# PEER's u rows as products of 512 columns, the halves added by VectorE, and half of the gated one-hot rows on GpSimd

**Profile.** One profiled execution on the slowest core, in us unless ns is written; L12 is line 12 of the kernel. 1 busy time (PEld: TensorE's weight loads), 2 busy tenths in 40 slices (PEclk: granted clock), 3 DMA queues, 4 the chain that ended last, 5 costly groups with the idle time before them and its releaser, 6 DMA issues. The chain is left out here.

```text
span 2577.8 us, 34290 instructions
## 1 busy us (share of the span) xinstructions
PE 2394.3 (93%) x13965; PEld 1589.4 (62%) x13965; DVE 1132.9 (44%) x2354; ACT 694.7 (27%) x1225; POOL 22.5 (1%) x38
## 2 busy tenths in 40 slices
PE   8999999989998888898988889899999999999997
PEld 6786768873222222222222247789998889788886
DVE  5657872130001110110000026268877774688885
ACT  2126663010000000000000013315454444454553
POOL 1000000000000000000000000000000000000000
PEclk9999999989999999989999988999999999999998
DMA  5365556519999999999999953207764447778773
GB/s 174 105 214 188 165 164 214 179 66 393 423 428 427 427 427 428 429 427 428 427 427 427 428 223 131 99 17 225 229 194 136 143 149 225 224 242 242 240 241 125
DMA packets 204940, 677.03 MB, mean 263 GB/s; under 512 B 14976, under 2 KB 137104, under 8 KB 180240
## 3 DMA queue, kind: packets, MB, share of 16 engines
q1 hardware_dynamic: 204816, 675.30, 71.0%
HBM read 657.40 MB, written 17.83 MB: 262 GB/s over the span
## 5 line engine op out<-in xcount | busy, mean ns | idle before, releaser
L990 PE MATMUL ps<-ring,tokens 128*34 128x512 f32 x1536 | 369.2, 635 | 31.4 <-DMA ring<-in_w_up 18.7
L570 PE MATMUL ps<-u,ring 128*128 128x272 f32 x1248 | 298.1, 395 | 1.1 <-DVE u L525 1.1
L990 PEld LDWEIGHTS ps<-ring,tokens 128*34 128x34 f32 x1536 | 92.5, 119 | 301.1 <-issue 241.4
L570 PEld LDWEIGHTS ps<-u,ring 128*128 128x128 f32 x1248 | 233.2, 190 | 51.3 <-issue 4.2
L1979 PE MATMUL ps<-m_hi,row_hi 128*128 128x256 f32 x1024 | 255.3, 287 | 1.8 <-ACT row_hi L2052 1.8
L1979 PE MATMUL ps<-m_lo,row_hi 128*128 128x256 f32 x1024 | 250.7, 283 | 0.0
L1161 DVE TENSOR_TENSOR hidden<-silu,ps 98x512 f32<-98x512 f32 x32 | 21.8, 682 | 505.4 <-PE ps L990 505.4
L1979 PEld LDWEIGHTS ps<-m_hi,row_hi 128*128 128x128 f32 x1024 | 195.9, 191 | 2.6 <-issue 1.9
L1979 PEld LDWEIGHTS ps<-m_lo,row_hi 128*128 128x128 f32 x1024 | 196.2, 192 | 0.0
L1838 DVE TENSOR_TENSOR row_lo<-u,row_hi 128x1024 fp32r<-128x1024 f32 x128 | 156.7, 1224 | 74.2 <-ACT row_hi L2052 73.8
L1838 DVE TENSOR_TENSOR row_lo<-rows,row_hi 128x1024 fp32r<-128x1024 f32 x128 | 156.4, 1224 | 62.7 <-ACT row_hi L2052 62.1
(11 more groups left out here) (386 smaller groups left out, 2979.8 us busy)
## 6 DMA issues: line engine op xcount, KB each, us to landing
ring<-in_w_gate SPq DMA_DIRECT2D x48, 2048.0 KB, 24.4
ring<-in_w_up SPq DMA_DIRECT2D x48, 2048.0 KB, 25.7
extra_early<-in_w_down SPq DMA_DIRECT2D x32, 2048.0 KB, 21.2
ring<-in_w_down SPq DMA_DIRECT2D x32, 2048.0 KB, 24.2
ring<-in_w_in SPq DMA_DIRECT2D x36, 1024.0 KB, 5.5
extra_early<-in_w_gate SPq DMA_DIRECT2D x16, 2048.0 KB, 24.7
extra_early<-in_w_up SPq DMA_DIRECT2D x16, 2048.0 KB, 25.7
rows<-in_peer_u SPq DMA_DIRECT2D x64, 512.0 KB, 3.6
```

The source lines that it names most:

```text
L570: last = pe.matmul(bank[:, 0:T], wt[:, k, c:c + P], src[:, k, :], start=k == 0, stop=k == kt - 1)
L990: last = pe.matmul(s.ps[HALF * j:HALF * j + CAP, 2 * c + u % 2, :], s.tokens[:, 2 * (u // 2) + k, :], rows[:, k, 1024 * c + 512 * j:1024 * ...
```

**Starting point.**

| what | value |
|---|---|
| time, median of 3 runs (lowest to highest) | 2577.44 us (2577.11 to 2580.03) |
| the profiled execution: its time, its span | 2580.09 us, 2577.8 us |
| TensorE matmuls busy | 2394.3 us (93%) |
| VectorE busy | 1132.9 us (44%) |
| ScalarE busy | 694.7 us (27%) |
| GpSimd busy | 22.5 us (1%) |
| the u rows' Gelu, first and last start | 1744.5 and 2196.5 us |
| `rest`, L1838, 128x1024 | 1224 ns each |
| `upper`, L2052, 128x1024 | 1057 ns each |
| Gelu, L2071, 128x256 | 384 ns each |
| copy of a group's product, L2047, 128x512 | 593 ns each |

**Task.**

```python
def peer_mixer(h, w_q, keys_1, keys_2, u_tab, v_tab):
    q = (hf @ w_q).reshape(t, PEER_HEADS, PEER_QUERY_DIM)
    s1 = jnp.einsum('thd,nd->thn', q[..., :half], keys_1)
    s2 = jnp.einsum('thd,nd->thn', q[..., half:], keys_2)
    v1, i1 = lax.top_k(s1, PEER_TOPK)
    v2, i2 = lax.top_k(s2, PEER_TOPK)
    ...
    experts = (e1 * PEER_N_KEYS + e2).reshape(t, PEER_HEADS * PEER_TOPK)
    gates = jax.nn.softmax(sc, axis=-1).reshape(t, PEER_HEADS * PEER_TOPK)
    ...
        a = jax.nn.gelu(jnp.einsum('td,ted->te', hb, u_tab[eb]), approximate=False)
        w = gb * a
        return jnp.einsum('te,ted->td', w, v_tab[eb])
```

**Modification.** The two parts of the tokens are placed side by side in one tile, `m2_pair`. The upper part of a `u` tile is multiplied by both in one product of 512 columns, so that a bank holds two halves: upper x upper, and upper x rest. The eight products of the rest of `u` go to the second half; seven of the eight wide products are placed before the wait for that rest, one behind it. ScalarE copies the second half to SBUF, VectorE adds the first half to it, and Gelu reads the sum from SBUF. GpSimd makes two of the four gated one-hot rows of each group, and the two quotas of VectorE's work a key and the cost booked for a group are lowered.

```diff
-LISTS_A_KEY = 1.5
-SPREAD_A_KEY = 2.0
+LISTS_A_KEY = 1.1
+SPREAD_A_KEY = 1.3
...
-                    for t in range(TOKENS):
+                    for t in range(TOKENS // 2):
                         k = TOKENS * g + t
                         dve.tensor_scalar(h1[:, t, :], s.iota[:, 0:KEYS], e1[:, k:k + 1], gate[:, k:k + 1],
                                           ALU.is_equal, ALU.mult)
...
-                    yield 1.5
+                    yield 1.0
+
+            def add_halves(i):
+                dve.wait_ge(halved, i + 1)
+                dve.tensor_tensor(s.two_sums[i % 2], s.ps[:, i % 2, 0:SEQ], s.two_sums[i % 2], ALU.add)\
+                   .then_inc(summed, 1)
...
                 rest(i)
+                if i:
+                    add_halves(i - 1)
                 room = min(room, 0.0) + (SPREAD_A_KEY if len(pace.listed) == BATCHES else LISTS_A_KEY)
             pace.key = KEYS - 1
             for _ in work:
                 pass
+            add_halves(KEYS - 1)
...
+        @block.gpsimd
+        def _(pool):
+            pool.wait_ge(turned_out, BATCHES * QT)
+            for g in range(groups):
+                if g >= 2:
+                    pool.wait_ge(product, g - 1)
+                h1 = hot_buffers(g)[0]
+                for t in range(TOKENS // 2, TOKENS):
+                    k = TOKENS * g + t
+                    last = pool.tensor_scalar(h1[:, t, :], s.iota[:, 0:KEYS], e1[:, k:k + 1], gate[:, k:k + 1],
+                                              ALU.is_equal, ALU.mult)
+                last.then_inc(hot_half, 1)
...
             def spread_weights(g):
                 pe.wait_ge(hot, g + 1)
+                pe.wait_ge(hot_half, g + 1)
...
             def u_products(i):
                 pe.wait_ge(hi_done, i + 1)
                 if i >= 2:
-                    pe.wait_ge(gelu, i - 1)
-                out, hi, lo = s.ps[:, i % 2, 0:SEQ], s.row_hi[:, i % 2, :], s.row_lo[:, i % 2, :]
-                for k in range(KT):
-                    for m in (s.m2_hi, s.m2_lo):
-                        pe.matmul(out, hi[:, P * k:P * k + P], m[:, k, :], start=k == 0 and m is s.m2_hi, stop=False)
+                    pe.wait_ge(summed, i - 1)
+                out, hi, lo = s.ps[:, i % 2, :], s.row_hi[:, i % 2, :], s.row_lo[:, i % 2, :]
+                both = lambda k: s.m2_pair[:, k, :, :].rearrange("p c t -> p (c t)")
+                for k in range(KT - 1):
+                    pe.matmul(out, hi[:, P * k:P * k + P], both(k), start=k == 0, stop=False)
                 pe.wait_ge(lo_done, i + 1)
                 for k in range(KT):
-                    last = pe.matmul(out, lo[:, P * k:P * k + P], s.m2_hi[:, k, :], start=False, stop=k == KT - 1)
+                    pe.matmul(out[:, SEQ:2 * SEQ], lo[:, P * k:P * k + P], s.m2_hi[:, k, :], start=False, stop=False)
+
+                last = pe.matmul(out, hi[:, P * (KT - 1):P * KT], both(KT - 1), start=False, stop=True)
                 last.then_inc(hidden, 1)
...
             for i in range(KEYS):
                 act.wait_ge(hidden, i + 1)
+                if i >= 2:
+                    act.wait_ge(gelu, i - 1)
+                act.activation(s.two_sums[i % 2], s.ps[:, i % 2, SEQ:2 * SEQ], ACT.Copy).then_inc(halved, 1)
+                upper(i + 2)
+                act.wait_ge(summed, i + 1)
                 if i >= HELD:
                     act.wait_ge(kept[i % HELD], 16 * (i // HELD))
-                act.activation(s.held[:, i % HELD, :], s.ps[:, i % 2, 0:SEQ], ACT.Gelu).then_inc(gelu, 1)
-                upper(i + 2)
+                act.activation(s.held[:, i % HELD, :], s.two_sums[i % 2], ACT.Gelu).then_inc(gelu, 1)
```

More of the change, by code:

```diff
@@ L1814, in peer @@
     names = ("query", "query_out", "scores", "scores_out", "shifted", "exp", "lists", "turned", "turned_out", "m2_hi",
-             "m2_lo", "hi", "lo", "hidden", "gelu", "hot", "product", "spread", "weighted", "act_hi", "act_lo", "used", "y")
+             "m2_lo", "hi", "lo", "hidden", "halved", "summed", "gelu", "hot", "hot_half", "product", "spread", "weighted", "act_hi", "act_lo", "used", "y")
     (query, query_out, scores, scores_out, shifted, exped, lists, turned, turned_out, m2_hi, m2_lo, hi_done, lo_done, hidden,
-     gelu, hot, product, spread, weighted, act_hi, act_lo, used, y_out) = (s.sem(f"peer_{k}") for k in names)
+     halved, summed, gelu, hot, hot_half, product, spread, weighted, act_hi, act_lo, used, y_out) = (s.sem(f"peer_{k}") for k in names)
     row_in = [s.sem(f"peer_row_in{q}") for q in range(ROWS)]
@@ L1870, in _ @@
             dve.wait_ge(m2_hi, 1)
-            dve.tensor_tensor(s.m2_lo[:, :, :], s.m2, s.m2_hi[:, :, :].bitcast(F32), ALU.subtract).then_inc(m2_lo, 1)
+            dve.tensor_tensor(s.m2_lo, s.m2, s.m2_hi.bitcast(F32), ALU.subtract).then_inc(m2_lo, 1)
             room, work = LISTS_AHEAD, list_work(dve, s, pace, (scores_out, shifted, exped, lists))
@@ L2056, in upper_act @@
                 act.activation(s.act_hi[:, j % 2, :], s.act2[:, j % 2, :], ACT.Copy).then_inc(act_hi, 1)
-            act.activation(s.m2_hi[:, :, :], s.m2, ACT.Copy).then_inc(m2_hi, 1)
+            act.activation(s.m2_hi, s.m2, ACT.Copy).then_inc(m2_hi, 1)
             for m in range(QUERIES):
@@ L2149, in second_block @@
         s.y2 = flat[:, 0:QT * D].rearrange("p (j n) -> p j n", j=QT)
-        s.m2_hi, s.m2_lo = sb("m2_hi", [P, KT, SEQ], F32R), sb("m2_lo", [P, KT, SEQ], F32R)
+        s.m2_pair = sb("m2_pair", [P, KT, 2, SEQ], F32R)
+        at = SMALL["conf_w"][0] + 2 * KEYS
+        s.two_sums = [s.std[:, 0:SEQ], s.small[:, at:at + SEQ]]
+        s.m2_hi, s.m2_lo = s.m2_pair[:, :, 0, :], s.m2_pair[:, :, 1, :]
         s.row_hi, s.row_lo = (sb(k, [P, 2, D], F32R) for k in ("row_hi", "row_lo"))
```

**Estimate beforehand.** TensorE was taken to set the pace in the stage of the 128 u rows. Cheaper products (13 us) and shorter waits (8 us) made 21 us less: 2556 us, range 2541 to 2573, chance of faster 0.80.

**Effect.** Run time stayed within half a per cent, down by 0.27%.

The changed kernel takes 2570.31 us (median of 6 runs, 2567.87 to 2573.05) against 2577.65 us before (6 runs, 2574.81 to 2580.84). The ratio is 0.9973, with a 95% interval of 0.9962 to 0.9983: faster, by 7.3 us or 0.3%. Forecast were 2556 us, 21 us less.

A forecast was written before the change was run, and what follows sets the result against it.

The forecast's parts named there:

- The rate of the products: TensorE, u rows: 8 x 227 + 8 x 120 ns = 2.78 us a key, 0.10 us less, 13 us over 128 keys.
- Some 8 us back: TensorE's weight loads waiting for `row_lo` while one-hot rows are made: some 8 of 24.1 us idle time would return.
- Small new waits may appear: Keys with lists: VectorE would carry 2.74 us against 2.78 us a key, so small waits were possible; no size given.
- The bank-emptying chain: One-hot products' banks: copy, addition and Gelu delaying their emptying 0.6 us a key in 49 keys would lose 29 us.
- GpSimd's rows: Two of four gated rows a group on GpSimd: if they took long, 29 us lost against 21, about 2585 us.

**Why the prediction was right in direction and wrong in size.**

The main cause of the outcome: GpSimd's half of the gated rows brought the gain, and the wide products spent half of it. With GpSimd's half alone on the old products the kernel took 2564.2 us, 13.1 us less than before; with the wide products, the addition and the new quotas alone it took 2583.8 us, 6.5 us more. Together that is the 7.3 us measured.

- **The rate of the products** was forecast as 0.10 us a key, 13 us, by taking 512 columns at 227 ns and 256 at 120 ns. A key without other work went from 2.88 to 2.79 us; over 127 distances that is 11.0 us. Right in mechanism, 2 us too large.
- **"Some 8 us back" from TensorE's waits for the rest of `u`** is the step that failed: 3.2 us came back. The forecast set a chain of VectorE (the one-hot rows of a group, then the rest of `u`) shorter by 0.56 us against a bridge (the upper products that TensorE has ahead of its wait) shorter by 0.33 us. Both effects are real, and each is worth over 10 us, so their difference was a poor number. With GpSimd's half alone the waits in the keys with one-hot rows fell from 25.6 to 12.4 us. Shortening the bridge there, by putting three of the 16 narrow products behind the wait, brought them back to 22.5 us, and the changed kernel has 22.4 us. The chain was mis-sized: with GpSimd's half alone the key that waits with one group of one-hot rows went from 5.06 to 4.60 us, 0.46 us and not 0.56 us, since two rows fewer shortened VectorE's run of gated rows from 1.12 to 0.66 us. In the changed kernel the wait of such a key fell by 0.14 us (1.29 to 1.15 us), where 0.56 less 0.33 us would give 0.23 us. In the keys with two groups it fell by 0.03 us (0.40 to 0.37 us), since there the banks of the one-hot products were also emptied late (4.94 us, and 4.83 us with the copy and the addition left out).
- **"Small new waits may appear"** in the keys with lists was said and put at nothing in the sum, the second step that failed. They came to 5.4 us, the largest single miss. VectorE's load, 2.74 us against 2.78 us a key, was read as fitting, but its work comes in lumps: the addition, which waits for ScalarE's copy, a list operation of 2.28 us and the rest stand in one line. With the copy and the addition left out, and with them upper x upper, the waits in these keys fell from 9.0 to 4.7 us and the time to 2563.3 us.
- **The bank-emptying chain**, named as the way to a loss of 29 us, exists and is small: in the changed kernel the one-hot products stood idle for it for 3.1 us in all, and without the copy and the addition all the waits in the keys with one-hot rows went only from 22.4 to 21.8 us.
- **GpSimd's rows**, the other way to a loss, were slow, 1363 ns each, and in the changed kernel it did not matter: they run beside VectorE and are needed only after the key's own products, and each group was ready at least 0.80 us before TensorE took it up. Only without the copy and the addition did four keys wait for them, 0.46 us each.
- **The range** of 2541 to 2573 us held the time, close to its upper end.

By these terms the stage of the u rows loses 11.0 + 3.2 - 5.4 = 8.8 us, where its measured length fell by 9.0 us (451.96 to 442.99). The time fell by less, 7.3 us, mainly because the last key's copy and addition now stand ahead of the v rows: from the last read of a bank to the first product of the v rows it is 3.53 us instead of 1.74 us. So of the 13.7 us by which the forecast of 21 us was too high, 2.0 are the rate, 4.8 the waits that did not come back, 5.4 the new waits and 1.5 the ends of the stage and rounding. The waits that remained were a matter of order: with the rest made ahead of the key's lists or one-hot rows, the changed kernel took 2547.04 us, and 0.9 us of its 22.4 us stayed. All eight wide products ahead of the wait, instead of seven, gave 2561.81 us.

How the costs of the wide products divide is settled only in part. The bridge is worth about 10 us in the keys with one-hot rows. In a key with one group that waits, the cost is the one wide product behind the wait: 5.06 us before and 5.29 us with the wide products alone, 4.60 us with GpSimd's half alone and 4.83 us with both, and 4.59 us when that product too stood ahead of the wait. In the keys with lists the addition and the number of products ahead of the wait act on the same waits, so what came back without the addition (14.0 us under the kernel before, 6.7 us more than the change) and with eight wide products ahead (14.2 us, 6.9 us more) can't be added up. What the lower quotas did by themselves was not tried, and neither was the rest ahead of lists and one-hot rows in the kernel before.

**What to carry to other kernels.**

When TensorE computes one part of a sum while another engine prepares the next operand, the length of the part ahead of the wait is a resource: a change that makes it cheaper shortens the cover as well, and the gain must be netted against that at the place of the wait. A step that waits is as long as the chain it waits for and what stands behind the wait; so put behind it only what needs the operand (one wide product moved ahead: 14.2 us under the kernel before instead of 7.3 us). Look for the wait's chain first; here moving one subtraction ahead of other work of the same engine was worth 23 us (30.3 us under the kernel before instead of 7.3 us), three times the whole change. Where two terms of a forecast nearly cancel, size each of them from the rows, and don't count on the remainder.

**What the runs showed of the hardware beyond expectation.**

GpSimd took 1363 ns for a gated row of 128 columns, where VectorE took 362 ns, 3.8 times as much. The Trainium skill, page "GPSIMD Engine Reference", section "Engine selection", puts elementwise work with one input on GpSimd at roughly line rate; for rows this short the trace does not agree, and not for its fastest rows either. The rows differed much: 16 of the 128 had no VectorE instruction beside them and took 785 to 798 ns, while the 33 with a whole `rest` of 1.2 us beside them took 2058 to 2531 ns. So GpSimd's pace hung on what VectorE did meanwhile; by what means is not shown. VectorE hardly felt the neighbour: `rest` went from 1224 to 1228 ns, the 512-column comparison from 683 to 680 ns.

A product of 512 columns started 231 ns before the next one, one of 256 columns 120 ns (medians), so two narrow ones cost 9 ns more than a wide one. The Trainium skill, page "TensorE: Matmul & The Clock Gate", section "Back-to-back issue gap", gives 262 and 518 cycles for the isolated gap, of which a saving of 6 cycles a pair, 2.5 ns at 2.4 GHz, would follow as an estimate; the trace shows more than three times that.

Gelu took 414 ns from SBUF and 384 ns from PSUM, for the same 128 x 256 values.
